# Mixer A's prompt tiles read as every fourth stored token

## What was changed

A new helper gives the stationary operand of a projection. For mixer A's prompt tiles it takes the tokens t, t+4, t+8, ... of the 512 stored ones (elements of 4 bytes, so 16 bytes apart) instead of 128 adjacent ones. The other mixers and the sample tiles take the same slice as before. The rotary table follows the new tokens, and so does the scattered copy of y: its 128 elements were written in runs of 8 with 16 elements between neighbours, and are now written in pairs with 64 elements between neighbours.

```diff
+        def tokens_of(a, kind, half, k, t):
+            v = a[:, slot_of(kind, half, k), :]
+            return v[:, t:SEQ:4] if kind == "A" and t < 4 else v[:, t * P:(t + 1) * P]
...
-                        op = pe.matmul(made(u, 0, 384), (act_hi, act_lo)[s][:, slot_of("A", 0, k), t * P:(t + 1) * P],
+                        op = pe.matmul(made(u, 0, 384), tokens_of((act_hi, act_lo)[s], "A", 0, k, t),
...
-                    sta = [lambda k, a=a: a[:, slot_of(kind, t // 4, k), t * P:(t + 1) * P] for a in (act_hi, act_lo)]
+                    sta = [lambda k, a=a: tokens_of(a, kind, t // 4, k, t) for a in (act_hi, act_lo)]
...
-                    dst = bass.AP(v.tensor, v.offset + 4 * t, [v.ap[0], [1, 4], [P, 4], [16, 8]])
-                    src = src.rearrange("p (x r k) -> p x r k", x=4, r=4)
+                    dst = bass.AP(v.tensor, v.offset + 16 * t, [v.ap[0], [1, 16], [P, 4], [64, 2]])
+                    src = src.rearrange("p (x r k) -> p x r k", x=16, r=4)
...
-def _rope(dim, blocks=False):
+def _rope(dim, places=False):
...
-    prompt, sample = _order(blocks)
+    prompt, sample = _order(places)
+    if places:
+        place = np.concatenate(prompt)
+        prompt = [place[t::4] for t in range(4)]
```

## What the kernel has to compute

```python
qa = cols(COL_A_Q, A_QK_WIDTH).reshape(B, S, A_HEADS, 2, A_QK_DIM).transpose(0, 2, 3, 1, 4)
ka = cols(COL_A_K, A_QK_WIDTH).reshape(B, S, A_HEADS, 2, A_QK_DIM).transpose(0, 2, 3, 1, 4)
va = split_heads(cols(COL_A_V, BRANCH_WIDTH), A_HEADS, A_V_DIM)
qa = apply_rope(rms_norm(qa, qn_a), cos_a, sin_a)
ka = apply_rope(rms_norm(ka, kn_a), cos_a, sin_a)
...
ya = diff_attention(qa, ka, va, lam)          # every query sees every key
ya = merge_heads(rms_norm(ya, subln_a) * (1.0 - lam_init))
```

## Baseline

| what | before |
|---|---|
| time, median of 3 | 2303.41 us |
| span of the profiled execution | 2300.6 us |
| busy: TensorE matmul / weight load | 98% / 92% |
| busy: VectorE / ScalarE / GpSimd | 75% / 49% / 3% |
| chain that ended last, TensorE's share | 87% |
| chain, projections at line 1122 | 52% |
| granted TensorE clock, mean | 0.999 |

### Profiler output for the unedited kernel

The page is one execution under the profiler, slowest core; times in us unless marked ns, Lnnn a source line. Parts: engine busy times, 40 slices in busy tenths (PEclk is TensorE's granted clock), DMA queues, the critical chain, the costliest instruction groups (busy, mean ns, idle before and its releaser), DMA issues.

```text
span 2300.6 us, 41723 instructions
## 1 busy us (share of the span) xinstructions
PE 2263.2 (98%) x15128; PEld 2125.2 (92%) x15128; DVE 1720.5 (75%) x4728; ACT 1116.4 (49%) x3059; POOL 58.3 (3%) x103
## 2 busy tenths in 40 slices
PE   7999999999999999999999999999999999999999
PEld 5888989999998999999888899899999989999998
DVE  7898888887886766677578867778887866676762
ACT  5667565444444444334357665754444353343340
POOL 0010120000000000000000102100000000000000
PEclk9999999999999999999999999999999999999999
DMA  7312321221111233322422111122111113332223
GB/s 287 116 48 68 113 91 70 96 94 61 56 51 45 80 113 121 101 99 66 161 81 82 55 64 48 55 84 88 74 42 51 48 52 104 108 119 92 90 94 115
DMA packets 78908, 200.28 MB, mean 87 GB/s; under 512 B 12272, under 2 KB 33392, under 8 KB 76912
## 3 DMA queue, kind: packets, MB, share of 16 engines
q1 hardware_dynamic: 62544, 171.87, 21.9%
q10 hardware_dynamic: 16160, 25.75, 3.1%
HBM read 176.59 MB, written 18.88 MB: 85 GB/s over the span
## 4 chain that ended last, share of the span: by engine, by line
PE 87%; DVE 7%; ACT 3%; issue 2%; DMA 0%; SPq 0%; DVEq 0%; ACTq 0%
PE ps_proj L1122 52%; PE ps_score L1166 12%; PE ps_pt L1166 9%; PE ps_pt L1315 2%; PE ps_score L1299 2%; PE ps_pv L1351 1%; PE ps_score L1283 1%; PE ps_pv L1332 1%; PE ps_tr L1365 1%; DVE top L2188 1%; PE ps_tr L1366 1%; PE ps_pv L1345 1%; ACT probs L1717 1%; PE ps_pt L1358 1%; ACT act_hi L1565 1%
## 5 line engine op out<-in xcount | busy, mean ns | idle before, releaser
L1122 PE MATMUL ps_proj<-w_hi,act_hi 128*128 128x384 f32 x1824 | 632.9, 347 | 4.8 <-DVE act_lo L2302 3.5
L1122 PE MATMUL ps_proj<-w_hi,act_lo 128*128 128x384 f32 x1824 | 612.7, 336 | 0.0
L1122 PE MATMUL ps_proj<-w_lo,act_hi 128*128 128x384 f32 x1824 | 612.4, 336 | 0.0
L1122 PEld LDWEIGHTS ps_proj<-w_hi,act_hi 128*128 128x128 f32 x1824 | 343.1, 188 | 9.4 <-ACT act_hi L1565 6.9
L1122 PEld LDWEIGHTS ps_proj<-w_lo,act_hi 128*128 128x128 f32 x1824 | 343.7, 188 | 0.0
L1122 PEld LDWEIGHTS ps_proj<-w_hi,act_lo 128*128 128x128 f32 x1824 | 343.0, 188 | 0.0
L1657 ACT ACTIVATE square<-ps_proj 128x256 f32<-128x256 f32 x228 | 88.1, 386 | 255.8 <-PE ps_proj L1122 255.5
L2121 DVE TENSOR_REDUCE ssq<-square 128x2 f32<-128x256 f32 (+1 forms) x228 | 95.5, 419 | 135.9 <-ACT square L1657 134.6
L2489 DVE TENSOR_TENSOR w_lo<-w_raw,w_hi 128x1536 fp32r<-128x1536 f32 (+3 forms) x105 | 169.6, 1616 | 13.3 <-ACT w_hi L1489 12.6
L1489 ACT ACTIVATE w_hi<-w_raw 128x1536 fp32r<-128x1536 f32 (+2 forms) x104 | 144.3, 1388 | 39.3 <-DVE merged L2470 18.3
L2398 DVE TENSOR_TENSOR s_lo<-s_raw,s_hi 128x512 fp32r<-128x512 f32 x224 | 150.8, 685 | 9.3 <-ACT s_hi L1820 7.5
(11 more groups left out here) (258 smaller groups left out, 5095.9 us busy)
## 6 DMA issues: line engine op xcount, KB each, us to landing
w_raw<-in_w SPq DMA_DIRECT2D x80, 768.0 KB, 5.7
s_raw<-in_w_gate SPq DMA_DIRECT2D x96, 256.0 KB, 3.2
strip<-in_w_strip SPq DMA_DIRECT2D x32, 512.0 KB, 6.5
w_raw<-in_w SPq DMA_DIRECT2D x24, 512.0 KB, 3.8
wb_raw<-in_w_branch SPq DMA_DIRECT2D x24, 512.0 KB, 3.8
first_ada<-in_w_first SPq DMA_DIRECT2D x8, 1024.0 KB, 13.0
w<-in_w_gate SPq DMA_DIRECT2D x32, 256.0 KB, 3.8
parked<-y_t ACTq DMA_DIRECT2D x4, 1536.0 KB, 5.1
```

What stands on the lines that cost most here:

```text
L1122: op = pe.matmul(out, sta[s](k), mov[m](k), start=(k == 0 and n == 0), stop=(k == chunks - 1 and n == 2))
```

## Timing with the edit

Slower: a run takes 1.5% more time than it did.

The changed kernel took 2338.15 us (median of 4 runs, 2336.9 to 2340.03), the kernel before in the same session 2303.26 us: a ratio of 1.0153, 95% interval 1.0141 to 1.0165, or about 35 us slower. Nothing else changed in kind: 41723 instructions as before, the same traffic, and a mean granted TensorE clock of 0.999 as before.

The account below looks back on a forecast made before the run. The prediction took TensorE's products in mixer A to bound the kernel; hidden strided loads added nothing and copies of y at most a fraction of a microsecond, giving 2304 us, no change, range 2300 to 2336 us.

Parts of the forecast that it names:

- What bounds the kernel in mixer A's projections: In mixer A units, TensorE bounds the kernel: products start about 0.17 us apart without a gap, each with its own weight load.
- The slack of a load: Beside mixer A's matmuls, a load holds its port about 105 of 173 ns between products, leaving about 65 ns.
- a reading with one useful element in a line can keep up: For 768 strided weight loads: SBUF reading does not set the column rate, so loads stay hidden and this term is nothing.
- The way to the other side: Strided loads at half speed, about 210 ns: pace 173 to 213 ns, 768 products, 31 us more, 2334 us; slower by over 0.2%: 0.38.
- The copies of y: ScalarE's 32 copies may each move 100 ns either way, some 3 us in all; at most a fraction of a microsecond reaches the end.

## Looking back

### Why the prediction was wrong

The measured cause is the weight loads of mixer A's prompt tiles. With tokens 16 bytes apart a load takes 329 ns instead of 188, the products follow each other at 233 ns instead of 173, and 768 of them make the 45 us by which TensorE's matmul time grew. With the strided loads alone in the kernel it took 2337.5 us; with the rest of the change alone 2303.3 us, as before the change.

**What bounds the kernel in mixer A's projections: right.** The prediction put the cost or its absence on TensorE's stream of products, with one load each, and the trace shows the cost there and nowhere else.

**The slack of a load: about right.** The prediction estimated that some 65 ns of the 173 ns between two products are free, so that a load could grow by that much unseen. With every third token as the stationary operand a load took 253 ns, 65 ns more, and the pace went only from 173 to 176 ns. With tokens 16 bytes apart a load took 141 ns more and the pace grew by 60, so that 81 ns were hidden: the slack was somewhat larger than estimated. The Trainium skill's page "TensorE: Matmul & The Clock Gate", section "LDWEIGHTS (loading the stationary operand)", states a load time of columns / 1.2 ns, from which I estimate 107 ns for 128 columns. The traces agree for adjacent columns (0.8 ns each beside a fixed part), and they put it at about 1.9 ns for columns that are 16 bytes apart.

**The step that failed:** "a reading with one useful element in a line can keep up". It was argued from the load's column rate being half that of the moving operand, hence that the reading of SBUF had room. That inference does not follow: a load's rate for adjacent columns shows what limits it there, not how far away the next limit is. A load with one element in each 16 bytes took, by estimate, 2.4 times as long per column (0.8 + (329 - 188) / 128 = 1.9 ns against 0.8, if the fixed part of a load stayed as it was). The pace that these loads set, 233 ns for 128 columns or 1.8 ns each, says nearly the same. With two elements in each 16 bytes, by taking every second token, the load took 194 ns and the kernel 2303.5 us, so the step would have been right at half the stride. The Trainium skill's page "Advanced Engine Details and Errata", section "SBUF Cachelines", says that at least two hits on a 16-byte line are needed to absorb the access latency; the loads at strides of 1, 2, 3 and 4 elements (188, 194, 253, 329 ns) agree with it.

**The way to the other side: right mechanism, two terms off.** The prediction's slower case had the load at half speed, a pace of 213 ns, and so 31 us more, 2334 us. (Its own estimate of 210 ns for such a load would give a pace of 210; where the other 3 ns come from it does not say.) The pace came to 233 ns, so that term was 768 x 60 ns = 46 us and not 31. A term that the sum did not have went the other way: TensorE's waits for VectorE and ScalarE in mixer A's stages fell from 7.4 to 0.8 us in layer 0 and from 3.2 us to none in layer 1, and the time outside busy matmuls by 9.0 us altogether. The two errors, 15 us too little and 9 us too much, partly cancel, so that it was in part luck that the 2334 us lay close to the measured 2338. The range ended at 2336, since it was built around that sum with no room for a load slower than half speed.

**The copies of y: right in the outcome, on a misread premise.** The new pattern was priced at a fraction of a microsecond at the end; with the new placing of the copy and adjacent loads the kernel took 2303.3 us, and a copy 474 ns instead of 468. One reason given was that ScalarE waits for TensorE before nearly all of these copies. The trace of the kernel before has 44 such waits before 80 copies, and only 12 of them before mixer A's 48 (1 between 80 and 280 us, 11 between 1200 and 1420 us); the other 32 are before another mixer's copies. The plain copy of 278 ns, against which the scattered one was held, is that other mixer's too; mixer A's own plain copies, of the sample tiles, take about 350.

### What to carry to other kernels

A stationary operand may be strided only as far as the load still hides under its matmul. Compare the pace of the products with the loads' cost per column, and here count on more than twice that cost once each 4-byte element lies alone in 16 bytes (329 ns in place of 188); two in 16 bytes cost nearly nothing (194 ns). When a stage that the busiest engine bounds gets slower, look for the waits in that stage as well: they shrink, and part of the cost is paid out of them.

### What was not expected of the hardware

The duration of the load did not climb evenly with the stride: 188, 194, 253 and 329 ns for 1, 2, 3 and 4 elements of 4 bytes. A doubling of the 16-byte lines touched (stride 2) was all but free, while half of the elements alone in their line (stride 3) cost 65 ns and all of them (stride 4) 141. And the hidden part was large: 65 ns more on each of 768 loads moved the kernel by 3 us, 141 ns more moved it by 35.
